# One list of single pieces for the triangular inverses of a gated delta layer, last block in a bank of its own

### What does this kernel compute?

```python
Lmat = where(strict, einsum('bhnid,bhnjd->bhnij', kb, k) * decay, 0)
T = triangular_solve(eye + Lmat, eye, lower=True, unit_diagonal=True)
u, w = T @ (v * beta), T @ (kb * exp(G))
def step(state, xs):
    v_new = u_c - w_c @ state
    o = qd_c @ state + a_c @ v_new
    state = state * gl_c + kd_c.T @ v_new
```

### Which lines change?

The two tables that placed work between the steps (`RECUR`, `PREPARE`, and with them `SOLVE_AT`) and the seven steps by pair go. In their place stands one list, `LEVELS`, of single pieces, each for one chunk, which PE, DVE and ACT all walk. Merges of different pairs now lie between each other; recurrence, convolutions, bisection, solve and selection are pieces of the same list. The last product of the last merge (`x2`) goes to a part of bank 4 in place of bank 0 or 2, and ACT copies its operand into free rows of `inv` in place of `n1`. Waits follow the new order. The arithmetic pieces are the same.

```diff
-        RECUR = [[(0, "ks")], [(0, "vn")], [(0, "ds")], [(1, "ks")], [(1, "vn")], [(1, "ds")], []]
-        PREPARE = {(0, 4): 0, (0, 5): 1, (0, 6): 2, (1, 0): 3, (1, 1): 4, (1, 4): 5, (2, 1): 6, (2, 4): 7}
+        LEVELS = [("cut", 0), ("conv", 6), ("cut", 1), ("silu", 6), ("turn", 0), ("turn", 1), ("n0", 0), ("conv", 7),
+                  ("n0", 1), ("x0", 0), ("silu", 7), ("x0", 1), ("turn", 3), ("b", 0), ("n1", 0), ("n1", 1),
+                  ("solve", 0), ("cut", 2), ("x1", 0), ("ks", 0), ("x1", 1), ("tr", 0), ("turn", 2), ("b", 1),
+                  ("solve", 1), ("n2", 0), ("tr", 1), ("n0", 2), ("x2", 0), ("solve", 2), ("n0", 3), ("cut", 3),
+                  ("x0", 2), ("b", 2), ("n2", 1), ("vn", 0), ("n1", 2), ("solve", 3), ("x2", 1), ("ds", 0),
...
+                  ("vn", 3), ("x1", 5), ("turn", 7), ("tr", 4), ("ds", 3), ("n0", 6), ("sel", 2), ("qd", 0),
+                  ("n2", 4), ("tr", 5), ("ks", 4), ("n0", 7), ("n2", 5), ("b", 5), ("x2", 4), ("x0", 7), ("x0", 6),
...
+                  ("x1", 7), ("ks", 5), ("tr", 6), ("b", 7), ("tr", 7), ("n2", 6), ("vn", 5), ("n2", 7), ("x2", 6),
+                  ("ds", 5), ("x2", 7)]
...
-        def delta_pairs(pre, step_x, rec):
-
-            for p in range(PAIRS):
-                for i in range(STEPS):
-                    step_x(p, i)
-                    for x, piece in RECUR[i] if p else ():
-                        rec(2 * p - 2 + x, piece)
-                    if (p, i) in PREPARE:
-                        pre(PREPARE[p, i], "b")
+        def last_block(x):
+
+            return heads(bank(4))[0:HALF_P, :, x * HALF_P:(x + 1) * HALF_P]
...
         def delta_pe(pe):
+                if kind in ("n0", "n1"):
+
+                    if kind == "n1":
+                        pe.wait_ge(d_invx, n_turned("x0", c))
                     else:
+                        pe.wait_ge(d_invx, n_turned("turn", c))
+                        if c >= 2:
+                            pe.wait_ge(d_top, nth(("tr",), "tr", c - 2))
...
+                elif kind == "x2":
+                    pe.wait_ge(d_n1s, n_product("n2", c))
+                    if nth(("x2",), "x2", c) > 1:
+                        pe.wait_ge(d_inv, nth(("x2",), "x2", c) - 1)
+                    if c >= OWN - 1:
+
+                        pe.wait_ge(d_attn, 1)
+                    for h in range(H4):
+                        ins = pe.matmul(last_block(x)[:, h, :], inv[c % 4][HALF_P:P, h * HALF_P:(h + 1) * HALF_P],
+                                        invT[c][HALF_P:P, h * P + HALF_P:(h + 1) * P], start=True, stop=True)
...
-            delta_pairs(pre, step_x, rec)
+            for kind, c in LEVELS:
+                level(kind, c)
```

More of the change, by code:

```diff
@@ L859, in layer, with nth, n_product, n_second @@
         SELECT_PARTS = 5
-        RECUR = [[(0, "ks")], [(0, "vn")], [(0, "ds")], [(1, "ks")], [(1, "vn")], [(1, "ds")], []]
-        PREPARE = {(0, 4): 0, (0, 5): 1, (0, 6): 2, (1, 0): 3, (1, 1): 4, (1, 4): 5, (2, 1): 6, (2, 4): 7}
-        PAIRS = NT // 2
-        def delta_pairs(pre, step_x, rec):
-            for p in range(PAIRS):
-                for i in range(STEPS):
-                    step_x(p, i)
-                    for x, piece in RECUR[i] if p else ():
-                        rec(2 * p - 2 + x, piece)
-                    if (p, i) in PREPARE:
-                        pre(PREPARE[p, i], "b")
+        LEVELS = [("cut", 0), ("conv", 6), ("cut", 1), ("silu", 6), ("turn", 0), ("turn", 1), ("n0", 0), ("conv", 7),
[13 rows of a table added]
+        PAIRS = NT // 2
+        def nth(kinds, kind, c):
+            return [at for at in LEVELS if at[0] in kinds].index((kind, c)) + 1
+        def n_product(kind, c):
+            return nth(("n0", "n1", "n2"), kind, c)
+        def n_second(kind, c):
+            return nth(("x0", "x1", "x2"), kind, c)
+        def n_turned(kind, c):
+            return nth(("turn", "x0"), kind, c)
+        def n_blocks(kind, c):
+            return nth(("x0", "x1"), kind, c)
+        SOLVE_ROWS = ((1, 6), (6, 10), (10, 13), (13, BASE))
         TAIL = [("rec", OWN - 1, "ks"), ("q", 0), ("rec", OWN - 1, "vn"), ("s", 0), ("rec", OWN - 1, "ds"), ("rows", 0),
@@ L885, in layer @@
         TAIL += [("t", A_HEADS - 2), ("rec", OWN, "n2"), ("t", A_HEADS - 1), ("rec", OWN, "yt"), ("end", 0)]
[L888 to L894, removed]
         def blocks(ap, lo, n, at):
@@ L986, in pre_dve @@
                 dve.tensor_tensor(attnT, bank(4), attnT, ALU.mult).then_inc(d_attn, 1)
-        SOLVE_AT = {(0, 2): (1, 4), (0, 3): (4, 7), (0, 4): (7, 10), (0, 5): (10, 13), (1, 0): (13, BASE)}
         def low_dve(dve, step, k, q0=1, q1=BASE):
@@ L1005, in delta_dve @@
         def delta_dve(dve, step):
[L1006 to L1015, removed]
-                    dve.transpose(inv[c % 4], invT[c]).then_inc(d_invx, 1)
[L1018 to L1025, removed]
-                    queries_dve(dve, step)
[L1027 to L1055, removed]
@@ new lines, in level @@
+            def level(kind, c):
+                x = c % 2
+                if kind == "turn":
+                    dve.wait_ge(inv_back[c // 2 % 2], INV_BACK * (c // 4 + 1))
+                    if c in (2, 3):
+                        dve.wait_ge(raw_done, QU + 1)
+                    if c >= 4:
+                        dve.wait_ge(d_dx, n_second("x2", c - 4))
+                    dve.transpose(inv[c % 4], invT[c]).then_inc(d_invx, 1)
+                elif kind == "x0":
+                    dve.wait_ge(d_dx, n_second(kind, c))
+                    for at in range(0, P, 2 * BASE):
+                        ins = dve.tensor_scalar(blocks(invT[c], at, BASE, at + BASE),
+                                                blocks(bank(2 * x + 1), at, BASE, at + BASE), -1.0, None, ALU.mult)
+                    ins.then_inc(d_invt, 1)
+                    dve.wait_ge(d_invt, n_blocks(kind, c))
+                    dve.transpose(inv[c % 4], invT[c]).then_inc(d_invx, 1)
+                elif kind == "x1":
+                    dve.wait_ge(d_dx, n_second(kind, c))
+                    for at in range(0, P, 4 * BASE):
+                        ins = dve.tensor_scalar(blocks(invT[c], at, 2 * BASE, at + 2 * BASE),
+                                                blocks(bank(2 * x + 1), at, 2 * BASE, at + 2 * BASE), -1.0, None,
+                                                ALU.mult)
+                    ins.then_inc(d_invt, 1)
+                elif kind == "x2":
+                    dve.wait_ge(d_dx, n_second(kind, c))
+                    dve.tensor_scalar(blocks(invT[c], 0, HALF_P, HALF_P), last_block(x), -1.0, None, ALU.mult
+                                      ).then_inc(d_inv, 1)
+                elif kind == "conv":
+                    conv_dve(dve, step, c)
+                elif kind == "solve":
+                    low_dve(dve, step, 1, *SOLVE_ROWS[c])
+                elif kind == "sel":
+                    selected_dve(dve, step, c)
+                elif kind == "qd":
+                    queries_dve(dve, step)
+                elif kind == "b":
+                    pre_dve(dve, step, c, "b")
+                elif kind in ("ks", "vn", "ds"):
+                    rec(c, kind)
@@ L1148, in delta_act, with level @@
         def delta_act(act):
[L1149 to L1169, removed]
+            def level(kind, c):
+                x = c % 2
+                if kind in ("n0", "n1"):
+                    act.wait_ge(d_n1, n_product(kind, c))
+                    act.activation(n1[x], bank(2 * x), ACT.Copy).then_inc(d_n1s, 1)
+                elif kind == "tr":
+                    act.wait_ge(d_tr, nth(("tr",), kind, c))
+                    act.activation(top(inv[c % 4])[0:HALF_P, :, :], top(bank(2 * x))[0:HALF_P, :, :], ACT.Copy
+                                   ).then_inc(d_top, 1)
+                elif kind == "n2":
+                    act.wait_ge(d_n1, n_product(kind, c))
+                    act.activation(top(inv[c % 4])[HALF_P:P, :, :], top(bank(2 * x + 1))[HALF_P:P, :, :], ACT.Copy
+                                   ).then_inc(d_n1s, 1)
+                elif kind == "silu":
+                    conv_silu(act, c)
+                elif kind == "cut":
+                    cut_act(act, CUTS - CUTS_LATE + c)
+                elif kind == "b":
+                    pre_act(act, c, "b")
+                elif kind in ("ks", "vn", "ds"):
+                    rec(c, kind)
             def rec(c, piece):
@@ L1304, in pre_pe @@
                     pe.wait_ge(d_upper, NT)
+                elif c == OWN:
+                    pe.wait_ge(d_kd, c)
+                    pe.wait_ge(d_bv, c)
+                    for x in range(2):
+                        pe.wait_ge(d_inv, nth(("x2",), "x2", OWN - 2 - x))
                 else:
@@ L1318, in delta_pe @@
         def delta_pe(pe):
[L1319 to L1351, removed]
-                    else:
[L1353 to L1357, removed]
-                        ins.then_inc(d_dx, 1)
@@ new lines, in level @@
```

(48 more changed lines are left out.)

### What does the profiler show before the change?

The page is one execution under the profiler, slowest core; times in us unless marked ns, Lnnn a source line. Parts: engine busy times, 40 slices in busy tenths (PEclk is TensorE's granted clock), DMA queues, the critical chain, the costliest instruction groups (busy, mean ns, idle before and its releaser), DMA issues.

```text
span 874.1 us, 8035 instructions; the slowest of 8 cores (859.0 to 874.1 us)
## 1 busy us (share of the span) xinstructions
PE 688.5 (79%) x2602; PEld 407.6 (47%) x2602; DVE 492.1 (56%) x1168; ACT 304.8 (35%) x685; POOL 170.7 (20%) x198
## 2 busy tenths in 40 slices
PE   3589999999997876999998688575847766486665
PEld 1586644456446866867578333221313222132222
DVE  0653856568679657445164674847465473844444
ACT  4423667657657421254231331221303121121111
POOL 2002001101001000000003245241434324143320
PEclk9599898888988897889988789797998879799999
DMA  8995936446210110070568999999999999999995
GB/s 244 341 291 151 291 125 204 146 133 204 80 41 15 42 68 1 1 217 1 145 193 253 342 341 341 332 337 343 333 339 340 338 337 330 342 340 341 332 338 175
DMA packets 51835, 199.00 MB, mean 228 GB/s; under 512 B 14609, under 2 KB 15377, under 8 KB 34129
## 3 DMA queue, kind: packets, MB, share of 16 engines
q0 software_dynamic: 23408, 151.27, 51.4%
q1 hardware_dynamic: 28386, 47.22, 18.2%
HBM read 197.39 MB, written 1.08 MB: 227 GB/s over the span
## 4 chain that ended last, share of the span: by engine, by line
PE 52%; DMA 24%; DVE 15%; ACT 4%; issue 3%; SPq 0%; another core or an unknown queue 0%; POOL 0%; POOLq 0%; DVEq 0%; ACTq 0%
DMA arena<-uv_tab,idx 19%; PE pair L2071 16%; PE pair L1832 11%; PE pair L1786 3%; DMA arena<-uv_tab,half_idx 3%; PE pair L560 3%; PE pair L1610 2%; PE pair L1657 2%; PE pair L1331 2%; PE pair L1575 2%; DMA arena<-x 1%; PE pair L1349 1%; PE pair L1387 1%; ACT arena L498 1%; DVE arena L1941 1%
## 5 line engine op out<-in xcount | busy, mean ns | idle before, releaser
L1832 PE MATMUL pair<-arena,diag 128*128 128x512 f32 x512 | 260.3, 664 | 122.1 <-ACT diag L1862 119.3
L1941 DVE CUSTOM_DVE_ANT_0 arena<-arena 128x1024 f32<-128x1024 f32 x128 | 155.4, 1223 | 153.1 <-DMA arena<-uv_tab,idx 151.7
L1832 PEld LDWEIGHTS pair<-arena,diag 128*128 128x128 f32 x512 | 104.7, 212 | 277.1 <-ACT diag L1862 160.8
L1757 POOL DMA_INDIRECT arena<-uv_tab,idx x126 | 132.9, 1054 | 434.4 <-PE pair L1832 216.5
L2071 PE MATMUL pair<-arena 128*128 128x512 f32 (+1 forms) x368 | 159.4, 597 | 0.0
L1862 ACT ACTIVATE diag<-ident,act 128x128 f32<-128x128 f32 x128 | 45.6, 395 | 195.5 <-DVE act L1928 180.0
L2071 PEld LDWEIGHTS pair<-arena 128*128 128x128 f32 x368 | 71.2, 212 | 78.0 <-issue 78.0
L672 DVE SCALAR_TENSOR_TENSOR own_rows<-arena,c_sb,own_rows 128x512 f32<-128x512 f32 x64 | 48.0, 750 | 22.3 <-DMA arena<-w_rows 20.7
L1873 ACT ACTIVATE gel<-dots 128x2 f32<-128x2 f32 (+1 forms) x66 | 13.4, 203 | 104.1 <-DVE dots L1941 104.1
L688 POOL DMA_DIRECT2D arena<-w_rows x32 | 17.1, 534 | 117.5 <-DVE own_rows L672 117.5
L833 ACT ACTIVATE own_rows<-arena,cut 128x1024 f32<-128x1024 f32 x32 | 36.6, 1142 | 0.4
(11 more groups left out here) (316 smaller groups left out, 847.2 us busy)
## 6 DMA issues: line engine op xcount, KB each, us to landing
arena<-w_rows POOLq DMA_DIRECT2D x32, 512.0 KB, 5.5
arena<-w_in SPq DMA_DIRECT2D x6, 2048.0 KB, 17.0
arena<-w_mod SPq DMA_DIRECT2D x8, 1024.0 KB, 31.4
arena<-w_query SPq DMA_DIRECT2D x4, 2048.0 KB, 10.9
arena<-x SPq DMA_DIRECT2D x2, 2048.0 KB, 14.0
arena<-w_out SPq DMA_DIRECT2D x2, 2048.0 KB, 10.3
arena<-row_tab SPq DMA_DIRECT2D x2, 1024.0 KB, 7.9
arena<-row_tab SPq DMA_DIRECT2D x4, 512.0 KB, 4.3
```

The costliest lines, as they stand in the source:

```text
L1757: pool.indirect_dma_start(out=ring[j % RING], out_offset=None, in_=uv_tab[:, :], in_offset=row).then_inc(row_in[j % RING], 16)
L1832: ins = pe.matmul(bank(hf), diag[j % 4][:, :], uv[:, D + hf * HALF:D + (hf + 1) * HALF], start=(j == 0), stop=(j == NJ - 1))
L1941: dve.tensor_tensor_reduce(out=junk[j % 2], in0=uv[:, 0:D], in1=h2, scale=1.0, scalar=0.0, op0=ALU.mult, op1=ALU.add, accum_out=dots[:, j: ...
```

### What were the times without the change?

| | |
|---|---|
| median of 3 executions | 871.88 us (870.58 to 874.28) |
| the profiled execution, its own time | 875.86 us |
| its span on the slowest core (core 3) | 874.1 us |
| spans of the eight cores | 859.0 to 874.1 us |
| busy share of the span: PE, DVE, ACT, POOL | 79%, 56%, 35%, 20% |
| chain that ended last: PE, DMA, DVE, ACT, issue | 52%, 24%, 15%, 4%, 3% |
| PE first and last in the merges of sizes 16 and 32 (L1331, first product) | 262.5 to 357.0 us |
| costliest group: PE L1832, the experts' sums | 260.3 us busy |

### Did it help?

Change in run time: -3.5%.

The changed kernel takes 844.26 us (median of 10, 841.20 to 847.12), the one before 872.12 us in the same comparison (median of 10, 870.58 to 881.34). The ratio is 0.9652 with a 95% interval of 0.9628 to 0.9676: 3.5% faster, some 28 to 30 us, where 7 us were forecast. The ratio compares the fast executions of both kernels, so it is not the quotient of the two medians, 0.968.

What follows compares the result with a forecast made beforehand. PE, busy 87.0 of the stage's 108.5 us, was taken as the bound, its idle 21.5 us as winnable. Terms: 9 idle - 1 start - 1 clock = 7 us, so 871.9 - 7 = 865 us, range 857 to 873.

Steps and rivals of the forecast that it cites:

- the idle time that would go: In the stage of the merges: 9 of PE's 21.5 us of idle time would go, filled by pieces of other chunks.
- the clock: In the stage, granted clock averaging 0.85: PE at the lower clock would cost 1 us of the gain for denser work.
- The cap: In the stage: only 9 of PE's 21.5 idle us go; dependences inside a chunk and DVE's own load keep the rest.
- The prediction's ceiling: In the stage of 108.5 us: PE's idle 21.5 us are what a better order can win.
- The start: Start of the stage: ACT's two bisection steps delay the first merge about 3 us, mostly won back; 1 us net loss.
- Time won here should reach the end: From the stage into the experts: the chain of waits passes through these pieces, so time won should reach the end.
- A last block in a bank of its own frees banks 0 and 2 earlier: Last product of the last merge: its own bank frees banks 0 and 2 earlier; no separate size given.
- The strongest way to the slow side: Strict list: early copies and solves of chunks 4 to 7 come 5 us later, read-back stalls DVE; about 877 us.

### Why the prediction of 865 us was wrong in size

The direction was right, but the forecast gain of 7 us was a quarter of the 28 to 30 us measured (844.26 against 872.12 us, ratio 0.9652). Two terms were mis-sized, the idle time that would go and the clock, and the second had the wrong sign.

**The main cause.** The new order gives PE a ready piece of another chunk nearly whenever it would have waited, and PE without gaps also kept its clock. On one and the same core the stage of the merges went from 107.7 to 75.6 us: 20.0 us of idle time and 12.1 us of busy time for the same products, the granted clock going from 0.84 to 0.97. Putting the old order back into the new code took the whole gain away (1.1% over the kernel before, interval 0.2% to 2.1%). Putting only the last block's bank back kept all of it (3.6% under the kernel before, against 3.5%).

**"I count on 9 of PE's 21.5 us of idle time; dependences inside a chunk and DVE's own load keep the rest": failed, mis-sized.** Of 20.7 us on core 5, 20.0 went. The cap was a guess and no row carried it. The rows had the answer: DVE was busy for about 70 of 107 us and ACT for 40, so both still had room when the stage shrank to 76 us, and each dependence is inside one chunk while eight chunks and the recurrence offer other work. The bound by rows was the busiest engine's time, and that was PE's. The prediction's ceiling, the 21.5 us of idle time, was itself too low: the stage fell by 32.1 us. DVE is now at 65.6 of 75.6 us and would be next.

**"PE at the lower clock costs part of the gain, 1 us": failed, with the wrong sign, and this is the larger error: it gave back 12.1 us, 13.1 us from the forecast, where the cap was off by 11.0.** It took the granted clock of 0.85 in the stage as one that denser work would still suffer. It was a property of the gaps: in the trace of the kernel before, 16 entries (8 products) behind the wait of 4.14 us take 3.75 us, where 16 take 1.95 to 2.05 us elsewhere. With twelve waits of 1.5 to 2 us put into the changed kernel and nothing else, PE's busy time rose from 75.0 to 88.3 us or more and the clock fell from 0.97 to 0.85 or less, and the kernel was 0.6% slower than before the change (interval 0.1% to 1.1%). With the gaps of the old kernel filled by products of no use the clock rose from 0.84 to 0.95, and the real products took 76.3 us. So the 87 us of "busy" that seemed to bound the stage held 12 us of slack over the 75 us that the products need without gaps.

This is where the Trainium skill bears, in TensorE: Matmul & The Clock Gate, section "HAM oscillation — how this bites in real kernels": waits of PE between short bursts bring its clock down again, and the next burst starts at half rate. The trace agrees behind the wait of 4.14 us, where the products take 1.8 to 1.9 times as long as elsewhere. It shows the lower clock also for waits of 1.5 to 2 us that come again and again, and there the slow products often start only some products behind the wait.

**What the clock alone bought.** In the old order, a small part: with 63 products of no use placed in the waits, the real products took 80.5 in place of 87.0 us on core 5, the stage went from 107.7 to 103.4 us, and the kernel gained 0.65% (interval 0.4% to 0.9%). The waits stayed as long as they were, since they are waits for DVE and ACT, and a wait for ACT and a misplaced batch of fillers took 2.2 of the 6.5 us. On the core whose clock rose most, to 0.97, the stage became 8.1 us shorter. In the new order PE hardly waits, so nearly each microsecond of its busy time is one of the stage.

**The start: right in its mechanism, its price true of some cores only.** The prediction expected a delay of the first merge by about 3 us through ACT's bisection steps, mostly won back, 1 us net loss. On cores 2 and 3 PE did wait 3.0 and 2.0 us for ACT's first copy, and these are the largest waits left in the stage. On the other six it waited for no copy there, as the steps were mostly done before the first products were. Measured from the first product, the next merge size began 6.0 to 7.1 us behind it before and 6.3 to 10.2 us after (medians 6.3 and 6.9). And PE used part of the time: on core 5 the first transposes of keys stood 6.0 us behind the first product and no longer 14.4, as they come earlier in the list and the convolution they need was done sooner.

**"Time won here should reach the end": held.** From the end of the stage to the end of the kernel core 5 took 500.3 us before and 499.5 us after. **"A last block in a bank of its own frees banks 0 and 2 earlier": true and small.** With the block back in banks 0 and 2 the stage had 3.5 us of idle time in place of 0.6 and was 2 us longer (median 78.1 against 76.0 us), under the resolution of the kernel's time. The strongest way to the slow side, a late read-back holding up the strict list, cost nothing that shows: on core 5 DVE waited 1.4 us for the read-back of the later chunks, and PE did not run out of other pieces meanwhile.

### What carries over to other kernels?

Where an engine is busy for most of a stage and idle in short waits, bound the gain by the busiest engine's time at its full rate, and take a share off only for a dependence that a row shows. For PE compare the same product's times over the whole stage, behind gaps and in dense stretches: if they differ, the busy time can hold slack that goes with the gaps, and a schedule that closes them wins twice. Filling gaps with products of no use is no substitute: at best it brings back the clock's part, and the waits for the partners stay.

### What did the runs show of the hardware?

- Twelve waits of 1.5 to 2 us, about every 9 us of the stage, went with a granted clock of PE of 0.78 to 0.85 on average, where it was 0.94 to 1.00 without them; it moved between its two levels (1.2 and 2.4 GHz). Eight entries (four products) of 128x128 fp32 took 1.06 to 1.16 us at the higher and 1.87 to 2.08 us at the lower.
- A 128x128 fp32 product stands as two entries in the trace, and in a row each product costs 0.23 to 0.25 us at the higher clock (30 fillers in 6.96 us, 7 in 1.73 us); taking it for 0.11 us spoiled one experiment.
- Lengths of the stage differed from core to core by 8.6 us with the twelve waits put in (108.0 to 116.6 us), while the changed kernel without them spread over 4.2 us. Idle time was 19.7 to 20.4 us on each core, so with the waits nearly all of the spread is in the busy time, that is in the clock.
- In the old order run in the new code, six cores did the attention stretch at a granted clock of 0.81 to 0.83 and in 83.6 to 85.2 us, two at nearly full clock and in about 75.5 us. What set that off was not tried. Six executions of the kernel before had cores with a mean clock of 0.87 to 0.88 in place of about 0.90, and these came two by two (0 and 1, 2 and 3, 4 and 5, or 6 and 7).
